# A state-space, pooling and convolution block with a 32-expert layer on one core: U summed channel-major and turned through DRAM, projections reordered, first weights in quarters, last steps without a jump

## What was changed

- U is summed with channels on the partitions, four wide matmuls per row block, the scale `rb_x` is built from a diagonal of reciprocal roots by one matmul, VectorE scales U (`ut`), ScalarE stores it to DRAM (`u_pass`) and SyncE loads it back turned (`u_f`).
- Projections 0, 1, 4 and 5 run right behind the U sums; 2, 3, 6 and 7 run behind the V sums by pairs of weight rows, and each pair that is used up frees a quarter of ring slot 0, which is loaded at once.
- The y sums with the state part read `sp` in place, in 64-row halves, with even and odd groups in the two banks; the zeroed copy `sz` is gone. The branch sums of squares are split in two (`branch_sums`), with their adds on GpSimd.
- The first gather is cut in two (six and two of eight row blocks, the second inside the first gate matmuls). From pair 2 on the next pair's gather stands ahead of the fourth gate unit, writing a second buffer `xtg_b` in turn. The biases of the next pair are cut in two.
- The top-4 mask takes two VectorE steps fewer. The last norm's weights are spread (`fnb`) in pair 2 instead of the last one. Unit 2 of the last pair is loaded in four pieces.
- In the last steps VectorE and ScalarE take the branch on `more < 1` with `finish()` inside it, and the loop of further rounds, with its own `finish()`, stands in the other arm.

```diff
+turned = u_pass.rearrange("(g h) (j x) -> j h g x", h=H, j=L8)
+sync.wait_ge(s.ut_stored, 16)
+for t in range(L8):
+    sync.dma_start(u_f[H * t:H * t + H, :].rearrange("h (g x) -> h g x", g=8),
+                   turned[L8 - 1 - t]).then_inc(s.u_ready, 16)
+for i in range(4):
+    if i < 3:
+        sync.wait_ge(s.proj_used, i + 1)
+    else:
+        sync.wait_ge(s.front_used, 3)
+    first_quarter(i)
-sync.wait_ge(s.front_used, 3)
-stream(0, 0, 0)
...
 # ScalarE
-for j in range(L8):
-    src = ps[:, j // 4, (j % 4) * P:(j % 4 + 1) * P].rearrange("p (g h) -> p g h", g=8)
-    last = A(z_sb[:, :, L8 - 1 - j, :], src, ACT.Copy, scale=rcq[:, j:j + 1])
-last.then_inc(s.z_ready, 1)
-act.wait_ge(s.ut_full, 1)
-A(u_f, ps[:, 6:8, :], ACT.Copy).then_inc(s.u_ready, 1)
+act.wait_ge(s.ut_scaled, 2)
+act.dma_start(u_pass, ut).then_inc(s.ut_stored, 16)
...
+with act.If(more < 1):
+    finish()
+with act.Else():
     with act.Fori(1, ROUNDS) as r:
         all_pairs(r)
+    finish()
...
 # VectorE
+def roots():
+    dve.wait_ge(s.sd_x, 1)
+    link(v.reciprocal(rcx, sdx))
+    dve.wait_ge(s.ld_cst, 16)
+    TT(r3(root_diag, NT), ident.unsqueeze(1).to_broadcast([P, NT, P]),
+       rcx.unsqueeze(2).to_broadcast([P, NT, P]), ALU.mult).then_inc(s.dg_ready, 1)
+def scale_u(b):
+    dve.wait_ge(s.rbx_ready, 1)
+    dve.wait_ge(s.front_used, 1)
+    TT(ut.rearrange("p (j q c) -> p q j c", j=L8, q=4)[:, 2 * b:2 * b + 2],
+       ps[:, b, :].rearrange("p (q j c) -> p q j c", q=2, j=L8),
+       rb_x.rearrange("p (j c) -> p j c", j=L8).unsqueeze(1).to_broadcast([P, 2, L8, NC]),
+       ALU.mult).then_inc(s.ut_scaled, 1)
+roots()
 build_gb(0, 0)
-scaled_sum()
 build_gb(0, 1)
-scaled_root()
+scale_u(0)
+scale_u(1)
...
-    last = v.tensor_tensor_scan(cum3[:, i, :], ones[:, 0:NE], eq3[:, i, :], 0.0, ALU.mult, ALU.add)
+    last = v.tensor_tensor_scan(cum3[:, i, :], ones[:, 0:NE], eq3[:, i, :], ngt[:, i:i + 1], ALU.mult, ALU.add)
 link(last)
-link(TS(ngt, ngt, -1.0, float(TOPK), ALU.mult, ALU.add))
-link(TT(cum3, cum3, wide(ngt.unsqueeze(2)), ALU.is_le))
-link(TT(eq3, eq3, cum3, ALU.mult))
+link(STT(out=eq, in0=cum, scalar=float(TOPK), in1=eq, op0=ALU.is_le, op1=ALU.mult))
...
+        if i == 0 and early:
+            dve.wait_ge(s.t_full, 3 * T + 1)
+            select(r, t, p + 1)
+            gathered(r, t, p + 1)
...
+with dve.If(more < 1):
+    finish(1)
+with dve.Else():
     with dve.Fori(1, ROUNDS) as r:
...
+    finish(ROUNDS)
...
 # TensorE, for each of the eight row blocks k
-for j in range(L8):
-    for q in range(4):
-        last = mm(ps[32 * q:32 * q + 32, j // 4, (j % 4) * P:(j % 4 + 1) * P],
-                  xg[:, k, j * NC:(j + 1) * NC], wu[:, q * P:(q + 1) * P], ...)
+for q in range(4):
+    last = mm(ps[:, q // 2, (q % 2) * TOK:(q % 2 + 1) * TOK], wu[:, q * P:(q + 1) * P], xg[:, k, :], ...)
+pe.wait_ge(s.dg_ready, 1)
+mm(ps[:, 7, 0:TOK], ones, root_diag, start=True, stop=True).then_inc(s.rb_full, 1)
+project(0)
+project(1)
+project(4)
+project(5)
...
-project(1, 2, 8)
-pe.wait_ge(s.z_ready, 1)
-for g in range(8):
-    last = nc.tensor.transpose(ps[:, 6 + g // 4, (g % 4) * P:(g % 4 + 1) * P],
-                               z_sb[:, g].rearrange("p j h -> p (j h)"), ident)
...
-project(2)
-project(3)
-project(4)
-project(5)
-project(6)
-project(7)
+for i in range(4):
+    for f in (2, 3, 6, 7):
+        project(f, 2 * i, 2 * i + 2, i)
...
+branch_sums(1, 1)
+pe.wait_ge(s.scan_done, 1)
+for m in range(4):
+    for r in range(2):
+        for q in range(4):
+            for e in range(2):
+                pair = 4 * q + m
+                last = mm(ps[32 * q:32 * q + 32, e, m * P:(m + 1) * P], sp[64 * e:64 * e + 64, :, r, pair],
+                          hc[r][64 * e:64 * e + 64, pair * P:(pair + 1) * P], ...)
+pe.wait_ge(s.hv_read, 1)
+branch_product(3, 0)
 pe.wait_ge(s.raw_conv, 1)
-branch_product(3, 0)
+branch_sums(0, 2)
...
 def experts(r, t, p, last_pair=False):
+    if p == 0:
+        gather(r, t, p, 0, 6)
     for k in range(NK):
+        if p == 0 and k == 2:
+            gather(r, t, p, 6, NK)
         gate_up(r, t, p, 0, k, last_pair)
...
+    early = p >= FIRST - 1 and not last_pair
+    if early:
+        gather(r, t, p + 1)
     for k in range(4, NK):
         gate_up(r, t, p, 1, k, last_pair)
...
-    if not last_pair:
+    if not early and not last_pair:
         gather(r, t, p + 1)
```

More of the change, by code:

```diff
@@ L496, in last_unit, with first_quarter @@
                         last_piece(u, j) or landed[place(n)], 16)
+            def first_quarter(i):
+                o = slice(i * UNIT // 4, (i + 1) * UNIT // 4)
+                sync.dma_start(slot(0)[:, o], source(0, 0)[:, o]).then_inc(landed[place(0)], 16)
             def all_units(r):
@@ L527, in _ @@
                 with sync.Fori(1, ROUNDS) as r:
-                    for n in range(RING):
+                    sync.wait_ge(s.unit_used, credit(r, 0, 0))
+                    for i in range(4):
+                        first_quarter(i)
+                    for n in range(1, RING):
                         stream(r, 0, n)
@@ L541, in _ @@
             tt = nc.gpsimd.tensor_tensor
+            pool.wait_ge(s.ld_vec, 16)
+            pool.wait_ge(s.ld_cst, 16)
+            tt(dsk, at(col, V_DS, 4).unsqueeze(2).to_broadcast([P, 4, H]),
+               diag16.unsqueeze(1).to_broadcast([P, 4, H]), ALU.mult).then_inc(s.side_ready, 1)
             pool.wait_ge(s.ld_cs, 16)
+            nc.gpsimd.tensor_scalar(at(prm, S_KI, 512), at(prm, S_KI, 512), -1.0, None, ALU.mult).then_inc(s.side_ready, 1)
             pool.wait_ge(s.sq_x, 3)
@@ L601, in _ @@
             nc.gpsimd.dma_start(xn[:, :], x_tok).then_inc(s.ld_x, 16)
+            pool.wait_ge(s.raw_pool, 1)
+            tt(sq_cp[:, 1, 0], sq_cp[:, 1, 0], sq_cp[:, 1, 1], ALU.add).then_inc(s.sq_added, 1)
+            pool.wait_ge(s.sq_ready, 1)
+            tt(sq_cp[:, 0, 0], sq_cp[:, 0, 0], sq_cp[:, 0, 1], ALU.add).then_inc(s.sq_added, 1)
             pool.wait_ge(s.raw_conv, 1)
@@ L1008, in _ @@
                           ps[:, 5, k * TOK:(k + 1) * TOK].rearrange("p (j c) -> p j c", j=L8), ALU.mult)
-            link(last)
+            last.then_inc(s.hv_read, 1)
+            dve.wait_ge(s.hv_read, 1)
             def tap(n, k):
@@ L1063, in _ @@
                 dve.wait_ge(s.y_th, b + 1)
-                for g in range(4 * b, 4 * b + 4):
-                    last = STT(out=zz.rearrange("p (j g h) -> p j g h", j=L8, g=8)[:, :, g, :],
-                               in0=r3(at(g1, g * P, P), L8), scalar=1.0,
-                               in1=r3(ps[:, b, (g % 4) * P:(g % 4 + 1) * P], L8), op0=ALU.add, op1=ALU.mult)
+                for m in range(4):
+                    last = STT(out=zz.rearrange("p (j g h) -> p j g h", j=L8, g=8)[:, :, 2 * m + b, :],
+                               in0=r3(at(g1, 512 * b + m * P, P), L8), scalar=1.0,
+                               in1=r3(ps[:, b, m * P:(m + 1) * P], L8), op0=ALU.add, op1=ALU.mult)
                 last.then_inc(s.z_done, 1)
+            dve.wait_ge(s.sd_ready, 2)
+            link(v.reciprocal(r_cp[:, 0:2], r_cp[:, 0:2]))
             for n in range(4):
@@ L1174, in y_out @@
                     v.tensor_copy(ysb[64 * i:64 * i + 64, 512:1024], ps[64:P, Y_BANK[i], :]).then_inc(s.y_free, 1)
+                early = p >= FIRST - 1 and not last
                 for i in range(2):
@@ L1263, in project @@
                               r3(wts(2 + k // 2), 2)[:, k % 2, f * P:(f + 1) * P], xg[:, k, :],
-                              start=(k == 0), stop=(k == NK - 1), skip_group_check=True)
-                if k1 < NK:
-                    return
+                              start=(k == 0 and (f % 2 == 0 or quarter is None)), stop=(k == NK - 1), skip_group_check=True)
                 if f == 7:
-                    last.then_inc(s.front_used, 2)
-                elif f % 2 == 1:
+                    if k1 == NK:
+                        last.then_inc(s.front_used, 2)
+                    else:
+                        last.then_inc(s.proj_used, 1)
+                elif f % 2 == 1 and k1 == NK:
                     last.then_inc(s.proj_full, 1)
@@ L1282, in _ @@
             for k in range(NK):
-                if k == 3:
-                    add_squares(0)
-                elif k == 4:
-                    add_squares(1)
-                elif k == 5:
-                    pe.wait_ge(s.ss_moved, 1)
-                    mm(ps[:, 7, 0:TOK], ones, ss_quarter, start=True, stop=True).then_inc(s.ss_x, 1)
-                    project(0, 0, 4)
-                elif k == 6:
-                    project(0, 4, 8)
-                elif k == 7:
-                    project(1, 0, 2)
+                if k in (3, 4):
+                    add_squares(k - 3)
+                elif k == 6:
+                    pe.wait_ge(s.ss_moved, 1)
+                    for i in range(NT):
+                        last = mm(ps[:, 7, i:i + 1], ss_quarter[:, i * P:(i + 1) * P], ones[:, 0:1], start=True, stop=True)
```

(80 more changed lines are left out.)

229 lines of the change are left out of this document (101 added, 128 removed).

## What the kernel has to compute

```python
hn = rmsnorm(x, norm_mix)                     # x: 256 tokens x 1024
proj = hn @ w_in                              # 1024 x 1536
u, p, bg, cg, hv = split(proj)                # 512, 256, 256, 256, 256 channels
y_ssm  = s5_mixer(u, ...)                     # 32 groups of 16 channels, 64 complex states each
y_pool = pool_mixer(p, ...)                   # causal window means, then a small product
y_conv = bg * conv3(cg * hv)                  # causal, three taps
mixed  = concat(rmsnorm(y_ssm), rmsnorm(y_pool), rmsnorm(y_conv)) * branch_norm
x = x + mixed @ w_out
x = x + moe_ffn(rmsnorm(x), ...)              # 32 experts, 4 per token, each 1024 -> 2 x 1024 -> 1024
return rmsnorm(x, final_norm)

# s5_mixer: h_t = a * h_(t-1) + B u_t ; y_t = Re(C h_t) + d * u_t
#           z = gelu(y) ; return z * sigmoid(z @ w_glu + b_glu)
# moe_ffn:  gate, up = x @ w_gu[e] + b_gu[e], clipped
#           (gate * sigmoid(1.702 * gate) * (up + 1)) @ w_dn[e] + b_dn[e], weighted by the router
```

## Baseline

| | us |
|---|---|
| time before, median of 3 (lowest, highest) | 1033.63 (1033.36, 1034.79) |
| the profiled execution's own time | 1034.69 |
| its span | 1032.4 |
| TensorE busy | 971.4 (94%) |
| VectorE / ScalarE / GpSimd busy | 275.0 / 120.8 / 50.9 |
| DMA moved | 421.40 MB, mean 408 GB/s |
| last rows of `w_in` landed | 26.85 |
| scan on VectorE | 46.9 to 65.9 |
| convolution ready (`raw_conv`) | 71.6 |
| first expert load issued | 69.27 |
| first gate matmul | 122.9 |
| load of unit 5 issued | 124.05 |

### One profiled run, no edit

One profiled execution on the slowest core, in us unless ns is written; L12 is line 12 of the kernel. 1 busy time (PEld: TensorE's weight loads), 2 busy tenths in 40 slices (PEclk: granted clock), 3 DMA queues, 4 the chain that ended last, 5 costly groups with the idle time before them and its releaser, 6 DMA issues.

```text
span 1032.4 us, 12815 instructions
## 1 busy us (share of the span) xinstructions
PE 971.4 (94%) x5472; PEld 399.8 (39%) x5472; DVE 275.0 (27%) x588; ACT 120.8 (12%) x214; POOL 50.9 (5%) x38
## 2 busy tenths in 40 slices
PE   8999999999999999998989999898989999999995
PEld 6875534343434343432324333332424243332431
DVE  7874422131312222221122121221222122211222
ACT  3335300000000000000000000000000000000003
POOL 2950000000000000000000000000000000000000
PEclk9999999999999999999999999999999999999999
DMA  9559899999999999999999999999999999999994
GB/s 357 212 190 439 344 414 429 420 434 431 426 423 434 431 428 433 430 434 429 434 429 435 429 434 428 435 430 434 427 437 430 433 429 434 430 433 432 431 415 165
DMA packets 22961, 421.40 MB, mean 408 GB/s; under 512 B 2640, under 2 KB 2768, under 8 KB 8976
## 3 DMA queue, kind: packets, MB, share of 16 engines
q1 hardware_dynamic: 21344, 417.60, 94.8%
q10 hardware_dynamic: 1280, 1.77, 0.6%
q0 software_dynamic: 304, 1.57, 0.4%
HBM read 418.70 MB, written 1.05 MB: 407 GB/s over the span
## 4 chain that ended last, share of the span: by engine, by line
PE 65%; DMA 31%; DVE 2%; issue 1%; SPq 1%; ACT 0%; DVEq 0%; ACTq 0%
PE ps L1549 22%; PE ps L1570 21%; DMA ring<-w_dn 18%; DMA ring<-w_gu 12%; PE ps L1534 5%; PE ps L1635 4%; PE ps L1262 2%; PE ps L1309 2%; DMA ring<-w_in 2%; PE ps L1564 1%; PE ps L1481 1%; PE ps L1602 1%; DVE arena L1174 1%; PE ps L1439 1%; PE ps L1300 0%
## 5 line engine op out<-in xcount | busy, mean ns | idle before, releaser
L1549 PE MATMUL ps<-ring,arena 128*64 128x512 f32 x2048 | 455.1, 600 | 22.1 <-DMA ring<-w_gu 22.1
L1549 PEld LDWEIGHTS ps<-ring,arena 128*64 128x64 f32 x2048 | 144.1, 138 | 309.9 <-issue 283.2
L1570 PE MATMUL ps<-ring,arena 128*64 128x512 f32 x1024 | 230.1, 597 | 10.4 <-DMA ring<-w_dn 10.4
L1177 DVE TENSOR_SCALAR arena<-ps 128x512 f32<-128x512 f32 x32 | 22.1, 692 | 450.3 <-PE ps L1549 450.3
L1570 PEld LDWEIGHTS ps<-ring,arena 128*64 128x64 f32 x1024 | 69.3, 137 | 147.7 <-issue 125.5
L1174 DVE COPY arena<-ps 64x512 f32<-64x512 f32 x32 | 22.2, 694 | 193.6 <-PE ps L1570 193.6
L1635 PE MATMUL ps<-arena 128*128 128x512 f32 x128 | 59.1, 605 | 13.7 <-DVE arena L1174 13.7
L1534 PEld LDWEIGHTS ps<-arena,xn 128*128 128x128 f32 x512 | 58.4, 192 | 12.5 <-issue 12.5
L1534 PE MATMUL ps<-arena,xn 128*128 128x128 f32 x512 | 61.4, 278 | 0.0
L1197 DVE TENSOR_TENSOR acc<-ps,acc 128x512 f32<-128x512 f32 x64 | 44.3, 691 | 28.3 <-PE ps L1635 28.2
L616 POOL TENSOR_TENSOR xn<-acc,arena 128x512 f32<-128x512 f32 x2 | 2.5, 1270 | 931.8 <-DVE acc L1197 931.8
(11 more groups left out here) (259 smaller groups left out, 455.0 us busy)
## 6 DMA issues: line engine op xcount, KB each, us to landing
ring<-w_gu SPq DMA_DIRECT2D x61, 4096.0 KB, 29.7
ring<-w_dn SPq DMA_DIRECT2D x28, 4096.0 KB, 26.8
ring<-w_dn SPq DMA_DIRECT2D x8, 1024.0 KB, 24.1
ring<-w_gu SPq DMA_DIRECT2D x4, 2048.0 KB, 13.2
ring<-w_dn SPq DMA_DIRECT2D x3, 2048.0 KB, 17.2
ring<-w_in SPq DMA_DIRECT2D x5, 1024.0 KB, 16.2
ring<-w_out SPq DMA_DIRECT2D x4, 1024.0 KB, 17.2
ring<-w_gu SPq DMA_DIRECT2D x4, 1024.0 KB, 25.7
```

The costliest lines, as they stand in the source:

```text
L1177: TS(gsb, ps[:, 2 + 2 * i, :], LIMIT, None, ALU.min).then_inc(s.g_ready, 1)
L1549: last = mm(ps[64 * h:64 * h + 64, 2 + 2 * e + b, :], xtg[:, k, 64 * e:64 * e + 64], r3(slot(n), 4)[:, k % 4, FE * b + 512 * h:FE * b + 51 ...
L1570: last = mm(ps[64 * h:64 * h + 64, Y_BANK[e], :], act_t[e][:, (kf % 4) * P + (kf // 4) * 64:(kf % 4) * P + (kf // 4) * 64 + 64], r3(slot(n ...
```

## A guess before measuring

The prediction took the kernel as bound by the weight stream from 124 us on. Its terms, 5.1 + 0.95 + 0.4 + 3.0 = 9.4 us less, gave 1024.2 us, range 1020.0 to 1029.0.

## Timing with the edit

New time over old: 0.9971, so close to no change.

| | before | after |
|---|---|---|
| time, median (lowest, highest) | 1034.66 us (1033.14, 1035.40) | 1031.57 us (1029.94, 1033.78) |
| span of the profiled execution | 1032.4 us | 1028.5 us |
| TensorE busy | 971.4 us | 979.5 us |
| DMA moved | 421.40 MB | 422.40 MB |
| first gate matmul | 122.93 us | 120.51 us |

Twenty runs of each gave a ratio of 0.9971 (95% interval 0.9965 to 0.9978), 3.1 us less. The profiled executions lie 3.9 us apart.

The account below looks back on a forecast made before the run.

Parts of the forecast that it names:

- Step 1: Whole kernel from 124 us on: bound by the weight stream, DMA share 1.00 at 432 GB/s; an earlier restart moves the end.
- the three terms of the front: Ahead of the stream's restart: projections moved 5.1 us, gather split 0.95 us, shorter mask chain 0.4 us; restart 6.4 us earlier.
- Step 2: Front, TensorE: sixteen projection matmuls ahead of the V sums; V and scan 1.8 us later, the stage behind 5.1 us earlier.
- Step 3: Ahead of the first gate matmuls: two of eight gather steps move behind them, 0.95 of 3.79 us saved.
- Step 4: Router, ahead of the stream's restart: the shorter mask chain gives 0.4 us.
- Step 5: Tail: VectorE's 3.12 us of issue, jumping over the round loop; falling straight through should save about 3 us.
- The strongest way to the other side: Front: U's DRAM trip queues behind the front's loads, V starts 8 us late, near 1036 us; chance of slower 0.04.

## Looking back

### Why the prediction was wrong

The prediction was 1024.2 us, 9.4 us less than before; the change brought 3.1 us (ratio 0.9971, 0.9965 to 0.9978).

**Main cause of the measured gain.** It has two parts. The last steps no longer jump over the code of the further rounds: with this part alone the kernel took 1032.20 us beside 1034.10, a ratio of 0.9984 (0.9976 to 0.9993), so 1.7 of the 3.1 us. The rest goes back to the front, which was 1.6 us ahead at the router's mask. Up to the load at 292 us this lead shrinks to 0.1 us, mostly because the product for the last norm's weights (1.13 us) was moved into the third pair. In the last pair, which no longer has that product, 1.3 us come back: from that load to the end of the last expert product the kernels that have it in the third pair take 724.7 to 725.0 us, those that have it in the last pair 726.2 to 727.2. So 1.7 us of the last steps, 1.3 us of the last pair and 0.1 us of the front make up the 3.1 us.

**Step 1, the stream sets the end from 124 us on.** Wrong, and by this step the three terms of the front (5.1, 0.95 and 0.4 us) were to reach the end in full. A DMA share of 1.00 says that something is queued, not that nobody waits for TensorE: units are issued only as TensorE frees slots, and up to about 292 us its work (54.0 us for a pair, no wait for weights) sets when. Every kernel here with the early restart has gaps of the stream near 182, 264 or 290 to 296 us instead, where the DMA share over 4 or 5 us falls to between 0.61 and 0.90 (before it is 0.97 or more there). The step that failed is to have read the restart at 124 us as the place where lead is fixed, when it is fixed at the load near 292 us, shortly behind which the share is 1.00 to the end. The restart itself came 2.4 us earlier (121.63 instead of 124.05 us) and not 6.4.

**Step 2, the front's 5.1 us from projections moved ahead of the V sums.** Wrong in size, and the largest part of the miss. The forecast counted TensorE's matmuls and let V and the scan come 1.8 us later. The V sums began 4.1 us later (45.90 us against 41.78), the last projections 5.0 us and the end of the scan 4.9 us later (70.8 against 65.9), and at the first output products 0.1 of the 5.1 us was there (69.02 against 69.08). The 1.1 us at the gelu transposes (1.8 and 2.2 in two more executions with the same front) come mostly from the state products in between, 2.75 us instead of 3.63, which the forecast did not count.

Two things held up V. U's trip through DRAM took 17.5 us, from the store's issue at 28.45 to its return at 45.9. Then the transposes behind the V sums waited for the skip term:

```profile
45.90 1.95 PE L1382 MATMUL ps<-ring 128*32 128x128 f32 x64 [1.09 <-DMA ring<-u_pass]
48.64 0.66 PE L1387 MATMUL ps<-arena,ring 128*128 128x128 f32 x4 [0.79 <-DVE ring L1005]
```

The skip term (L1005) was late because four copies of 16 columns, moved behind the state matrices, ran into GpSimd's work:

```profile
44.98 3.58 DVE L1001 COPY arena<-arena 128x16 f32<-128x16 f32 x1
45.06 3.52 DVE L1002 TENSOR_SCALAR arena<-arena 128x16 f32<-128x16 f32 x1
45.58 3.00 DVE L1005 TENSOR_TENSOR ring<-ps,arena 128x64 f32<-128x64 f32 x1
```

```profile
45.02 3.51 POOL L597 MEMSET ring<- 128x4096 f32 x1
```

At their old place they took 0.17 us each. Now the first took 1.42 us and ended with the GpSimd product that it met (44.99 and 44.96 us), and the last two ended with GpSimd's memset (48.56 and 48.58 against 48.53 us), and the skip term behind them with them. The Trainium skill, page "SBUF — State Buffer", section "SBUF: two separate sides", says that VectorE's two-port modes and GpSimd lock one port pair for a whole instruction and that the loser blocks fully; the trace agrees, with 3.5 us for a copy of 16 columns, though the records begin too close together (44.98 and 45.02 us) to tell which engine was first. With these copies at their old place and the first state matrices ahead of the wait for the roots (2.67 us), the last projections began at 48.9 us instead of 50.3 to 50.7 and the kernel took 1029.52 us (0.9963), 1.8 us less by the medians and 1.2 us by the ratios than the same kernel without that edit (0.9975). The gain is that of the copies: U's store went out 2.2 us sooner in that run, but the V sums began no sooner (45.16 and 45.62 us in two executions, against 44.90 to 45.90 in four without it).

Behind the projections 1.8 us more went to ScalarE. The forecast checked TensorE, the scan and the convolution at this stage, and not ScalarE's order. When projections 2, 3, 6 and 7 run by weight rows, all of them end together, so ScalarE's copy of the third projection output moved from 54.3 to 62.8 us, and in program order behind it stood 4.26 us of scalings and 1.6 us of the pool branch. With the scalings ahead of the wait, on top of the edit just told, the products began 1.4 us earlier and the kernel took 1028.85 us (0.9949), and 1.0 us of it arrived at the first gate matmul. The change's own trace also has a wait of 1.66 us for the copies that build the Toeplitz matrix, which took up to 11.6 us to land instead of 3.5 beside the quarters of the first slot. It cost nothing: two more executions of this front did not have it, and with the quarters held back until all projections were done the ratio stayed (0.9975 against 0.9976). With all these repairs the ratio is 0.9949 (0.9935 to 0.9962) instead of 0.9976 (0.9967 to 0.9985) without them, which no longer overlap. Of what is then still missing from 5.1 us, the wait for U's trip is about 1.9 us; the rest stays open.

**Step 3, 0.95 us from splitting the first gather.** The first gate matmul did come earlier by that much, and it was worth nothing: the second part, 1.09 us, follows inside the pair. With the gather whole again and the norm product back in the last pair the kernel was no slower (0.9963, 0.9949 to 0.9976).

**Step 4, 0.4 us from the shorter mask chain.** Right in kind; 0.2 us by the trace (2.55 us instead of 2.79 from the router's last logit product to the first mask product).

**Step 5, 3 us from the last steps, where VectorE jumped over the round loop.** Right in kind, too large in size. The 3.12 us of issue vanished, and ScalarE's last step ends 2.8 us sooner after the last expert product, but the way from there to the end grew: by 0.4 us in the change and 0.8 us with this part alone, which measured 1.7 us. The Trainium skill, page "Runtime: NRT & Kernel Launch", section "Instruction fetch mechanics", says that a taken branch out of the fetched window must fetch its target first; the trace agrees, with 3.12 us on VectorE across a jump and none without it. The fetch itself is in none of the rows read here, and the same edit also turned three computed wait values into constants; the second of these waits came 0.05 us behind the first, so they look small beside the jump.

**The strongest way to the other side** that the prediction named, U's trip holding up V, did happen in part: the V sums began 4.1 us late instead of 8, with a wait of 1.09 us for U, and TensorE's shorter stage behind them took that back.

### What to carry to other kernels

When a stream shows a DMA share of 1.00, look at who frees its slots: follow the issue time of the same load in both traces up to the last place where the stream's queue runs empty, and count only the lead that is left there. Work moved from one stretch bound by an engine to another bound by the same engine is a wash, however early the first load goes out. And when a producer's outputs are reordered so that they all end together, read the program order of every engine that takes them: one late copy at the head of an in-order engine drags everything that stood behind it.

### What the runs showed of the hardware

- Small matmuls on 32 rows did not get cheaper by being fewer: the 16 instructions of four row groups took 1.11 us, the 12 of three groups 1.10 us and the 4 of one group 1.07 us, so cutting the biases of a pair into two pieces cost 2.17 us instead of 1.11, and the 0.80 us wait that this fills was smaller.
- 0.5 MB to DRAM and back as eight loads of 64 KB took 6.2 us for the store and then up to 11.2 us from the first load's issue to the last landing, while the front's weights were landing (DMA share 1.02 to 1.05 at 403 to 413 GB/s from 28 to 40 us). With the store issued 2.2 us sooner, the products that read it began no sooner (45.16 us against 44.90).
- The products with the state part took 2.1 us from two 64-row halves in four executions (2.75 us in the change's own, with 0.33 us standing) and 3.7 us from the padded copy.
